# Weight order about gate B, where two modulation blocks run, and which local products stand ahead of the state in a 2-layer decoder step

## The diff under test

- `SEQ`: gate B's two halves now stand next to each other and ahead of table 0. Before, layer 0 had two modulation blocks and table 0 between them, layer 1 table 0.
- TensorE's order there: gate B half 0, kernel of table 0, gate B half 1, as before, but a slot is now found by key and not by counting. In layer 0 it no longer runs modulation blocks 10 and 11 after gate B's first half, in layer 1 no longer after the two halves of v.
- In both layers block 10 runs between the halves of the gated unit, block 11 after the first half of the second up projection (`fu1`), with VectorE's part to match.
- `s5_out`: the kernel of table 1 and the local products of table 0 and of two of the four pairs of positions of table 1 stand ahead of the wait for state 31; before, those of table 0 alone.
- So that kernel 1 is ready for them, ScalarE copies it ahead of states 30 and 31 (before: ahead of 31), and VectorE adds its diagonal 24 instructions of the scan after that of kernel 0, one step ahead of the scan's end (before: behind the end).

```diff
 def weight_sequence():
-        ada = list(range(4, 12)) if l == 0 else [10, 11]
+        ada = list(range(4, 10)) if l == 0 else []
...
-        seq += [("GB", l, 0)] + [("ada", l, b) for b in ada] + [("tc", l, 0), ("GB", l, 1)]
-        seq += [("tc", l, k) for k in range(1, 8)]
-        seq += [("GLU", l, 0), ("GLU", l, 1), ("OUT", l, 0), ("OUT", l, 1)]
-        ada = list(range(10)) if l == 0 else []
+        seq += [("GB", l, 0), ("GB", l, 1)] + [("tc", l, k) for k in range(8)]
+        seq += [("GLU", l, 0), ("ada", l, 10), ("GLU", l, 1), ("OUT", l, 0), ("OUT", l, 1)]
+        ada = ffn_ada(l)
...
+def ffn_ada(l):
+    return [(l, 11)] + ([(l + 1, b) for b in range(10)] if l + 1 < DEPTH else [])
...
 # TensorE
+        def within(l, k, b):
+            bank = banks.take(e, act_done, ("z", l, k, b))
+            e.wait_ge(act_done, act_done.at(("kt", l, k)))
+            e.wait_ge(dve_done, dve_done.at(("ktd", l, k)))
+            for tau in range(2 * b + 2):
...
         def s5_out(l, s0):
             s = s0
+            s_next = kernel_of(l, 1)
+            yb = {(0, b): within(l, 0, b) for b in (3, 2, 1, 0)}
+            for b in (3, 2):
+                yb[1, b] = within(l, 1, b)
             for k in range(8):
...
                 for b in (3, 2, 1, 0):
+                    if (k, b) not in yb:
+                        yb[k, b] = within(l, k, b)
                     e.wait_ge(act_done, act_done.at(("state", l, 31)))
...
             gate_half(l, "GB", 0)
-            ada_due()
             s0 = kernel_of(l, 0)
             gate_half(l, "GB", 1)
             s5_out(l, s0)
             glu_half(l, 0)
+            ada(l, 10)
             glu_half(l, 1)
 # ScalarE
         def gb_half(l, half):
...
-                if n % 2:
+                if n % 2 and n + 20 * half < 39:
                     state_copy(l, 11 + 10 * half + n // 2)
...
             kernel_evac(l, 1)
+            state_copy(l, 30)
             state_copy(l, 31)
 # VectorE, in glu_stage
+                if n == 22:
+                    modulation(l, 10)
 # VectorE, main
             advance(chain, 30)
-            mod_due()
-            mod_due()
             kernel_diag(l, 0)
+            advance(chain, 24)
+            kernel_diag(l, 1)
             advance(chain, 1000)
-            for k in range(1, 8):
+            for k in range(2, 8):
                 kernel_diag(l, k)
...
-            later = list(range(10)) if l + 1 < DEPTH else []
+            later = ffn_ada(l)
```

More of the change, by code:

```diff
@@ L109, in weight_sequence @@
                 if ada and name != "fu0":
-                    seq.append(("ada", l + 1, ada.pop(0)))
+                    seq.append(("ada",) + ada.pop(0))
     return seq
+def ffn_ada(l):
+    return [(l, 11)] + ([(l + 1, b) for b in range(10)] if l + 1 < DEPTH else [])
 SEQ = weight_sequence()
+POS = {key: n for n, key in enumerate(SEQ)}
 def build_nc():
@@ L333, in _ @@
         e = Eng(h)
-        used = [0]
         def weights(key):
-            n = used[0]
-            assert SEQ[n] == key, (SEQ[n], key)
-            used[0] += 1
+            n = POS[key]
             e.wait_ge(w_ld[n % NWS], w_ld[n % NWS].at(key))
@@ L549, in kernel_of @@
             return s
+        def within(l, k, b):
[3 more added lines that the diff above has]
+            for tau in range(2 * b + 2):
+                lo = max(tau, 2 * b)
+                n = 2 * b + 2 - lo
+                h.matmul(bank[:, 256 * (lo - 2 * b):512].rearrange("p (i b c) -> p i b c", i=n, b=16), lhsT=KTx[:, k % 4, tau, :],
+                         rhs=place(k, lo - tau, n), start=(tau == 0), stop=(tau == 0), skip_group_check=(tau > 0))
+            return bank
         def s5_out(l, s0):
             s = s0
+            s_next = kernel_of(l, 1)
+            yb = {(0, b): within(l, 0, b) for b in (3, 2, 1, 0)}
+            for b in (3, 2):
+                yb[1, b] = within(l, 1, b)
             for k in range(8):
-                s_next = kernel_of(l, k + 1) if k == 0 else None
-                yb = {}
                 W, _ = tc_view(s)
-                e.wait_ge(act_done, act_done.at(("kt", l, k)))
-                e.wait_ge(dve_done, dve_done.at(("ktd", l, k)))
-                within = [(), (), (), (3, 2, 1, 0)] if k == 0 else [(b,) for b in range(4)]
                 for b in (3, 2, 1, 0):
[L563 to L569, removed]
+                    if (k, b) not in yb:
+                        yb[k, b] = within(l, k, b)
                     e.wait_ge(act_done, act_done.at(("state", l, 31)))
@@ L574, in s5_out @@
                                 p = slice(32 * q, 32 * q + 32)
-                                ins = h.matmul(yb[b][p, 256 * i2:256 * i2 + 256], lhsT=W[:, 2 * b + i2 + 1, q, ri, :],
+                                ins = h.matmul(yb[k, b][p, 256 * i2:256 * i2 + 256], lhsT=W[:, 2 * b + i2 + 1, q, ri, :],
                                                rhs=Hst[:, 4 * k + q, ri, :, :, :].rearrange("p a i w -> p a w i"),
@@ L594, in s5_out @@
                 ins.then_inc(mm_done.sem, mm_done.one(("y", l, k, 4)))
-                s = s_next
+                s, s_next = s_next, None
         def glu_half(l, half):
@@ L622, in down_half, with ada_behind @@
                     project(bank, s, m % 4, bA if g % 2 == 0 else bB, t0, tn, (name, l, m, ti))
-        def ada_due():
-            while SEQ[used[0]][0] == "ada":
-                ada(*SEQ[used[0]][1:])
+        def ada_behind(key):
+            n = POS[key] + 1
+            if SEQ[n][0] == "ada":
+                ada(*SEQ[n][1:])
         first_norm_and_s()
@@ L632, in _ @@
                 v_half(l, half)
-                ada_due()
+                ada_behind(("V", l, half))
             for half in range(2):
                 u_half(l, half)
-                ada_due()
+                ada_behind(("U", l, half))
             for half in range(2):
                 gate_half(l, "GA", half)
-                ada_due()
+                ada_behind(("GA", l, half))
             gate_half(l, "GB", 0)
-            ada_due()
             s0 = kernel_of(l, 0)
@@ L650, in _ @@
                     (up_half if name[:2] == "fu" else down_half)(l, name, half)
-                    ada_due()
+                    ada_behind((name, l, half))
             fd3_norm_and_s(l)
@@ L1610, in _ @@
         for l in range(DEPTH):
-            later = list(range(4, 12)) if l == 0 else [10, 11]
+            later = list(range(4, 10)) if l == 0 else []
             def mod_due():
@@ L1657, in _ @@
                     if i % 20 == 19 and later:
-                        modulation(l + 1, later.pop(0))
+                        modulation(*later.pop(0))
             advance(gen, 40)
```

## The program it belongs to

```python
for l in range(2):
    sh1, sc1, gt1, sh2, sc2, gt2 = split(silu(c) @ w_ada[l] + b_ada[l], 6)   # 12 blocks of 512 columns
    h = rmsnorm(x) * (1 + sc1) + sh1
    u, v, s, ga, gb = split(h @ w_in[l], 5)                     # 1024 columns each
    y_a = gelu(u) * (tril(W_s) @ rmsnorm(gelu(v)) + b)          # in chunks of 128
    hs  = associative_scan(a_bar, s @ B)                        # complex diagonal state
    z   = gelu(Re(C hs) + D * s)
    y_b = z * sigmoid(z @ w_glu + b_glu)
    x += gt1 * ((sigmoid(ga) * y_a + sigmoid(gb) * y_b) @ w_out)
    h = rmsnorm(x) * (1 + sc2) + sh2
    x += gt2 * (relu(h @ w_ff1)**2 @ w_ff2)                     # gt2: modulation blocks 10 and 11
```

## The kernel as it stood

| item | value |
|---|---|
| time, median of 3 | 2073.8 us |
| the profiled execution's own time / span of its slowest core | 2070.55 us / 2069.0 us |
| PE, DVE, ACT busy | 94%, 60%, 45% of the span |
| PE in the chain that ended last | 82% of the span |
| 410 to 445 us (gate B, second half, layer 0) | PE busy 25.03 of 35.00 us, granted clock 0.80 |
| 445 to 512 us (S5 output, layer 0) | PE busy 63.97 of 67.00 us, granted clock 0.97 |
| 1390 to 1420 us (gate B, second half, layer 1) | PE busy 30.00 of 30.00 us, DVE 26.78, granted clock 1.00 |
| 1420 to 1480 us (S5 output, layer 1) | PE busy 53.48 of 60.00 us, granted clock 0.97 |

### Profiler output for the unedited kernel

How to read it: one execution, slowest core, us unless ns; L and a number is a source line. 1 busy time by engine, 2 the same in 40 slices (tenths; PEclk the granted TensorE clock), 3 DMA queues, 4 the chain that set the end, 5 groups by cost and what they waited for, 6 DMA issues and landing times.

```text
span 2069.0 us, 38117 instructions; the slowest of 8 cores (2059.3 to 2069.0 us)
## 1 busy us (share of the span) xinstructions
PE 1937.6 (94%) x13512; PEld 1068.4 (52%) x13512; DVE 1234.7 (60%) x2676; ACT 923.8 (45%) x1847; POOL 156.1 (8%) x203
## 2 busy tenths in 40 slices
PE   1678999989999999999999999998999999999996
PEld 0345455544555555555555545554455555555553
DVE  6876788851665376575553588885266424343447
ACT  3865743445456433335066574355446530302123
POOL 1001101101000110111000110100100000000000
PEclk9888999989999999999999999999999999999998
DMA  9724434424442457775346342111734132222114
GB/s 186 182 88 85 68 58 68 72 61 110 89 123 41 61 102 131 129 132 100 63 144 172 54 63 42 34 34 57 153 71 103 19 53 42 41 41 41 26 17 164
DMA packets 156458, 171.85 MB, mean 83 GB/s; under 512 B 7728, under 2 KB 151216, under 8 KB 156144
## 3 DMA queue, kind: packets, MB, share of 16 engines
q0 software_dynamic: 91728, 99.40, 30.7%
q1 hardware_dynamic: 33184, 51.76, 7.8%
q10 hardware_dynamic: 31360, 18.26, 3.4%
HBM read 225.32 MB, written 32.96 MB: 125 GB/s over the span
## 4 chain that ended last, share of the span: by engine, by line
PE 82%; DVE 7%; DMA 4%; issue 4%; ACT 2%; DVEq 0%; POOL 0%; ACTq 0%; POOLq 0%; SPq 0%
PE ps L345 59%; PE ps L346 8%; PE ps L493 6%; PE ps L568 3%; DVE sb_arena L1253 3%; DMA sb_wts<-w_in 2%; PE ps L575 2%; PE ps L472 2%; DMA sb_wts<-w_ada 1%; PE ps L367 1%; DVE sb_bB L1253 1%; PE ps L356 1%; DVE sb_bB L1483 1%; ACT sb_arena L656 0%; PE ps L505 0%
## 5 line engine op out<-in xcount | busy, mean ns | idle before, releaser
L345 PE MATMUL ps<-sb_hb,sb_wts 128*128 128x416 bf16 (+3 forms) x4480 | 903.6, 342 | 33.6 <-DVE sb_bA L1341 13.5
L345 PEld LDWEIGHTS ps<-sb_hb,sb_wts 128*128 128x128 bf16 x4480 | 432.5, 99 | 385.6 <-issue 53.2
L1315 DVE SCALAR_TENSOR_TENSOR sb_x<-ps,sb_mod,sb_x 128x416 f32<-128x416 f32 (+1 forms) x400 | 248.2, 642 | 161.8 <-PE ps L346 161.0
L345 PE MATMUL ps<-sb_bA,sb_wts 128*128 128x416 bf16 (+1 forms) x1680 | 332.3, 338 | 1.3 <-ACT sb_bA L1140 1.3
L345 PE MATMUL ps<-sb_bB,sb_wts 128*128 128x416 bf16 (+1 forms) x1680 | 332.3, 338 | 0.0
L1026 ACT ACTIVATE sb_tb<-ps 128x416 bf16<-128x416 f32 (+1 forms) x320 | 157.5, 515 | 339.8 <-PE ps L346 321.9
L345 PEld LDWEIGHTS ps<-sb_bA,sb_wts 128*128 128x128 bf16 x1680 | 164.0, 98 | 129.5 <-issue 1.5
L345 PEld LDWEIGHTS ps<-sb_bB,sb_wts 128*128 128x128 bf16 x1680 | 164.2, 98 | 128.6 <-issue 0.3
L346 PE MATMUL ps<-sb_hb,sb_wts 128*128 128x416 bf16 (+3 forms) x640 | 218.1, 341 | 0.0
L991 ACT ACTIVATE sb_hb<-sb_x 128x416 bf16<-128x416 f32 (+1 forms) x200 | 96.3, 538 | 169.0 <-DVE sb_x L1315 152.6
L1253 DVE TENSOR_TENSOR sb_arena<-sb_arena,sb_s5c 128x1024 f32<-128x1024 f32 (+2 forms) x152 | 150.3, 997 | 15.1 <-DVE sb_arena L1253 0.9
(11 more groups left out here) (156 smaller groups left out, 1774.9 us busy)
## 6 DMA issues: line engine op xcount, KB each, us to landing
sb_wts<-w_ff POOLq DMA_DIRECT2D x64, 512.0 KB, 8.1
sb_wts<-w_ada POOLq DMA_DIRECT2D x48, 512.0 KB, 9.9
sb_wts<-w_in POOLq DMA_DIRECT2D x40, 512.0 KB, 11.2
sb_x<-xT SPq DMA_DIRECT2D x8, 1664.0 KB, 18.3
sb_wts<-tctab POOLq DMA_DIRECT2D x16, 640.0 KB, 4.2
xs<-sb_x SPq DMA_DIRECT2D x4, 1664.0 KB, 6.3
sb_x<-xs SPq DMA_DIRECT2D x4, 1664.0 KB, 20.7
yT<-sb_x SPq DMA_DIRECT2D x4, 1664.0 KB, 6.5
```

The costliest lines, as they stand in the source:

```text
L345: h.matmul(bank[:, 0:tn], lhsT=wts[:, s, k, 128 * mm:128 * mm + 128], rhs=bufk(src, k, t0, tn), start=(k == 0), stop=False)
L1315: done(h.scalar_tensor_tensor(out=x[:, m, 0:hc], in0=p[:, 0:hc], scalar=mod[:, gate + m, 0:1], in1=x[:, m, 0:hc], op0=ALU.mult, op1=ALU.ad ...
```

## Timing with the edit

New time over old: 0.992, so faster.

The changed kernel takes 2057.05 us (median; the kernel before 2073.22 beside it): ratio 0.992, 95% interval 0.9906 to 0.9935, so 13.5 to 19.5 us less. The forecast was 2059 us. In some executions the cores of a die show a lower granted clock and a longer time (2260.69 us in one of the four here, up to 2393.7 us for the kernel before in the runs further down); the ratios leave these out.

What follows compares the result with a forecast made beforehand. TensorE was taken to bound the kernel where the change acts, unless VectorE's scan takes its place. About 14 us off layer 0 and 2 off layer 1, 16 off 2073.8, less 1 for friction: 2059 us, 8 times in 10 within 2052 to 2067.

Steps and rivals of the forecast that it cites:

- The three load waits: Layer 0, TensorE: waits of 5.04 us (table 0), 6.44 (gate B's second half) and 2.37 (table 2), 13.85 in all, would go.
- The clock: Layer 0, clock 0.80 in the stretch of the load waits: the slow stretches should give back another 3 us or so.
- The scan would keep up in layer 0: Layer 0, VectorE: the scan's stalls of 2.96 and 5.75 us came from TensorE's waits and would leave with them.
- 1 to 2 us before state 31 and about 1 us behind it: Layer 0, TensorE: still waits 1 to 2 us before state 31, and about 1 us for banks and kernel 2 behind it.
- The diagonal of kernel 1: One step ahead of the scan's end, it would wait for ScalarE, some 2 to 3 us.
- Layer 0, forecast at 14 us: Total claimed for layer 0, with load waits gone, clock gain and remaining waits: about 14 us less.
- Layer 1, forecast at 2 us: Total claimed for layer 1, where the scan, not a load, ends last: 2 us less.
- the wait for state 31 filled: Layer 1, TensorE's wait on the scan, 4.25 us: local products of table 1 would fill most of it.
- the state itself later by 2: Layer 1, state 31: coming later, it would take back about 2 us.
- the moved blocks at 3.5: Layer 1: modulation blocks hidden ahead of the wait for state 31, 3.5 us, would now run behind it.
- the wait for table 2 gone: Layer 1, TensorE: its 1.69 us wait for table 2 would go.
- The way it could have been slower: Both layers: block 10 delays the gated unit's second half, diagonal holds the scan 3.5 us, clock gain lost; about 2078 us, chance 0.03.

## Looking back

### Why the prediction was right

The time came out at 2057.05 us against 2059 forecast, and the cause is the one named: weight loads that stood behind short uses of a slot.

**Main cause.** With three weight slots, a load starts only when the use three places earlier in the order has ended. Before, two modulation blocks, each 0.88 us of work (64 products for both, 1.76 us) but a full slot, stood between the halves of gate B in layer 0. So table 0 could be loaded only once gate B's first half was done, and gate B's second half only once the first of the two blocks was, and TensorE waited 5.04 and 6.44 us for them on the slowest core. With the blocks moved and nothing else, the stretch from the first v product to the end of the S5 output in layer 0 fell from 325.3 to 314.7 us, and the whole by 8.1 of the 14.9 us of the full change (sums of stage medians over eight cores). Loading gate B's halves together, ahead of table 0, on top of that took away the waits for table 2 in both layers, 3.9 us more. Local products of table 1 ahead of the wait for state 31 added the last 2.9 us.

**The three load waits, taken as gone: right.** All 13.85 us of them are gone on the slowest core; both tables' kernels and gate B's second half start with no idle time before them.

**The clock, put at 3 us: right.** Before, the first seven products after the wait for gate B's weights took 2.58 us, the granted clock from 410 to 445 us being 0.80; after, the like seven took 1.41 us, and from 409 to 437 us the granted clock was 1.00, the higher of the two levels (2.4 GHz). From kernel 0 to the end of the S5 output in layer 0, the lower one (1.2 GHz) showed before only behind the three load waits, and after not at all. The Trainium skill ("TensorE: Matmul & The Clock Gate", Part 1) puts it as "the default state is throttled, and activity releases the throttle"; these rows agree. By an estimate from stage medians it gave 3.7 us: TensorE's busy time from v to the end of the S5 output in layer 0 fell by 5.5 us, of which 1.8 are the two blocks that left.

**The scan would keep up in layer 0, with 1 to 2 us before state 31 and about 1 us behind it: right.** On the slowest core 1.20 + 0.69 = 1.89 us, and 0.85 + 0.47 = 1.32 us. The diagonal of kernel 1, put ahead of the scan's last step, stalled VectorE 2.56 us, where 2 to 3 was estimated.

**Layer 0, forecast at 14 us: right in its terms, a little high in size.** By stage medians it gave 14.3 us up to the end of the S5 output, less 1.6 for the moved blocks further on, so 12.7. The three waits had been read from the slowest core, 13.85 us; over the eight cores their median was 11.9.

**Layer 1, forecast at 2 us: luck.** The terms given were the wait for state 31 filled (4.25 us at most), the state itself later by 2, the moved blocks at 3.5, and the wait for table 2 gone (1.69). They add up to 0.4 us, not 2. Measured were 3.8 us up to the end of the S5 output, less 1.6 for the blocks, so 2.2. Two of the terms were off:

- The moved blocks were charged double. Both of a layer are 1.76 us of work, and the stretches behind the S5 output grew by 1.6 us (657.4 to 659.0 in layer 0, 589.7 to 591.3 in layer 1), with no idle time before or behind a moved block on any core. That they had left the stretch from v to kernel 0 in layer 1 was worth nothing there: it took 216.8 us before and after, since its time at the lower clock rose from 5.1 to 8.9 us.
- Local products did not so much fill the wait as shift it. With all else changed but them, TensorE waited 5.63 us for state 31 in layer 1 on most cores; with them it waited 2.3 to 4.0 us for the diagonal of kernel 1, and 14 products behind that took 4.66 us on the slowest core instead of 2.97.

**What the forecast did not say: the local products are worth nothing by themselves.** Put alone into the kernel before, they made the ratio 1.0048 (interval 1.0004 to 1.0091), because the kernel of table 2 is then wanted sooner after table 0's last product, and table 2's load could only start there; that wait rose to 3.91 and 4.04 us. Loading table 0 ahead of gate B's second half again, in the changed kernel, brought just these waits back (3.91 and 4.00 us) and 9.4 us of stage time. The gain of the local products is thus bought by the order of the loads.

**The way it could have been slower** was a late second half of the gated unit behind the inserted block, in both layers, with the diagonal holding the scan 3.5 us in each and the clock's gain lost. (Two times 6.44, two times 3.5 and 3 on top of 2059 are about 2082 us, not the 2078 given.) No such wait shows: TensorE sat idle neither before nor behind the block, and the diagonal held the scan 2.6 us.

What stays open: the 2.9 us of the local products are a difference of stage medians; the ratios of the kernels with and without them (0.992 and 0.9944) have intervals that overlap. The new load order without the moved blocks was not run, nor one block moved alone, so the shares of 8.1, 3.9 and 2.9 us hold for this sequence of steps: without the new order, the local products cost 2.6 us on top of the moved blocks (1875.2 to 1877.8).

### What to carry to other kernels

Count a slot's uses, not its bytes: in a ring of three weight slots, a load can start when the use three places earlier ends, so two short uses in a row leave little time to load what follows them (11.48 us of waiting here, on the slowest core). Place short uses singly among long ones: moved so, the same blocks caused no wait. And look three places ahead of a use that holds its slot long: the load there comes late. Table 2 had to wait for the last product with table 0; with the two loads swapped it got the slot of gate B's second half, which was done earlier. Work that is moved ahead to fill one wait is missing where it stood, and may uncover the load that it was hiding: here a wait of 2.24 us became 3.91.

### What the runs showed of the hardware

- A short wait costs more than itself at times, in products at the lower clock behind it: behind an idle stretch of 3.97 us, 14 local products took 4.66 us. On four cores that idled only 2.34 to 2.42 us there, they took 4.54 to 4.61 us as well; behind idle stretches of 1.20 to 1.58 us, in layer 0, the like 14 took 2.97 on all eight cores.
- A table of 640 KB took 4.2 us from issue to landing (median of the 16 loads of the kernel before). By the Trainium skill ("DMA: Bandwidth & Descriptors", Anatomy of one DMA), a fixed 2.0 us and 436 GB/s for the bytes, an estimate would be 3.5 us; the measured 4.2 us decides, and it is about the wait, 3.91 and 4.00 us, that showed when table 0 was loaded ahead of gate B's second half in the changed kernel, so that table 2's load came late.
- Cores of one execution differ by up to 8 us in when they reach the first product of v (176.6 to 184.6 us before), and their spans keep most of that; a time that is the slowest core's moves by some microseconds with it, and the durations of most stages don't.
